# Mixture-of-experts encoder layer on one core: weight units taken four at a time from the fifth column pair on, odd pairs in the other PSUM banks, three units split ahead

## What was changed

From unit 8 on, the passes go over pairs of units: both high, both low, and in the next pair both low, both high. The odd gate/up pairs from the sixth (t = 5) on use the other half of PSUM. The lead is three units where it was two (units 13 to 26). The first eight units of an expert keep their order.

```diff
     def lead(u):
-        return 4 if u < 6 or u >= 30 else 3 if u < 13 or u >= 27 else 2
+        return 4 if u < 6 or u >= 30 else 3
+    PAIRED = 4
+    def up_banks(ex, u):
+        t, kind = divmod(u, 2)
+        return (other_set if t > PAIRED and t % 2 else bank_set)(ex) + 2 * kind
+    def before_in_bank(u):
+        t, kind = divmod(u, 2)
+        return u - (4 if t > PAIRED + 1 else 2)
+    HI, LO = 1, 0
+    def passes():
+        for t in range(PAIRED):
+            yield from ((2 * t, HI), (2 * t, LO), (2 * t + 1, LO), (2 * t + 1, HI))
+        parts = (HI, LO)
+        for u in range(2 * PAIRED, UNITS, 2):
+            if u == UNITS_UP + len(DOWN_PARTS):
+                parts = (HI, LO)
+            for part in parts:
+                yield from ((u, part), (u + 1, part))
+            parts = parts[::-1]
...
-        def up(ex, u):
+        def up(ex, u, part):
...
-            if t >= 1:
-                pe.wait_ge(sum_ready, UNITS_UP * ex + 2 * (t - 1) + kind + 1)
-            elif ex >= 1:
+            if first and t == PAIRED + 1:
+                if ex >= 1:
+                    pe.wait_ge(yr_ready, 4 * ex)
+            elif first and t >= 1:
+                pe.wait_ge(sum_ready, UNITS_UP * ex + before_in_bank(u) + 1)
+            elif first and ex >= 1:
                 pe.wait_ge(yT_ready, 2 * ex - 1)
-            b = bank_set(ex) + 2 * kind
-            for part in (HIGH_LOW, LOW_HIGH)[kind]:
+            b = up_banks(ex, u)
...
+            if not first:
+                mm.then_inc(unit_done, 1)
...
-            if d == 0 and dg == 0 and ex >= 1:
-                pe.wait_ge(yr_ready, 4 * ex)
+            if first and d == 0 and dg == 0:
+                pe.wait_ge(sum_ready, UNITS_UP * ex + UNITS_UP - 2)
...
-            for u in range(UNITS):
-                if u < UNITS_UP:
-                    up(ex, u)
-                else:
-                    down(ex, u)
+            for u, part in PASSES:
+                (up if u < UNITS_UP else down)(ex, u, part)
+                if part == FIRST_PART[u]:
+                    continue
```

More of the change, by code:

```diff
@@ L1947, in other_set @@
         return 4 - bank_set(ex)
+    PAIRED = 4
[16 more added lines that the diff above has]
+            parts = parts[::-1]
+    PASSES = list(passes())
+    FIRST_PART = {u: next(p for v, p in PASSES if v == u) for u in range(UNITS)}
     def shaped(t, u):
@@ L2027, in turn_rows, with down @@
             mm.then_inc(xT_done, 1)
-        HIGH_LOW, LOW_HIGH = (1, 0), (0, 1)
-        def up(ex, u):
+        def up(ex, u, part):
             t, kind = divmod(u, 2)
             n = UNITS * ex + u
-            if t == 0 and kind == 0:
+            first = part == FIRST_PART[u]
+            if first and t == 0 and kind == 0:
                 pe.wait_ge(xl_ready, ex + 1)
-            if t >= 1:
-                pe.wait_ge(sum_ready, UNITS_UP * ex + 2 * (t - 1) + kind + 1)
-            elif ex >= 1:
-                pe.wait_ge(yT_ready, 2 * ex - 1)
-            b = bank_set(ex) + 2 * kind
-            for part in (HIGH_LOW, LOW_HIGH)[kind]:
[L2045 to L2055, removed]
+            if first and t == PAIRED + 1:
[4 more added lines that the diff above has]
+            elif first and ex >= 1:
+                pe.wait_ge(yT_ready, 2 * ex - 1)
+            b = up_banks(ex, u)
+            w, x, width = ((wlo, xb, C2), (whi, xx, 2 * C2))[part]
+            w = shaped(w[n % R_SPLIT], u)
+            pe.wait_ge((lo_ready, hi_ready)[part], n + 1)
+            for i in range(2):
+                for k in range(KD):
+                    mm = pe.matmul(banks(b + i)[:, 0:width], w[:, k, i * P:(i + 1) * P], x[:, k], start=(first and k == 0),
+                                   stop=(not first and k == KD - 1), skip_group_check=True)
+            if not first:
+                mm.then_inc(unit_done, 1)
+        def down(ex, u, part):
             dg, d = divmod(u - UNITS_UP, len(DOWN_PARTS))
@@ L2060, in down @@
             b = (other_set(ex), bank_set(ex))[dg]
-            if d == 0 and dg == 0 and ex >= 1:
-                pe.wait_ge(yr_ready, 4 * ex)
-            if d == 0 and dg == 1:
+            first = part == FIRST_PART[u]
+            if first and d == 0 and dg == 0:
+                pe.wait_ge(sum_ready, UNITS_UP * ex + UNITS_UP - 2)
+            if first and d == 0 and dg == 1:
                 pe.wait_ge(sum_ready, UNITS_UP * (ex + 1))
@@ L2066, in down @@
                     pe.wait_ge(xl_ready, ex + 2)
-            if dg == 0:
+            if first and dg == 0:
                 pe.wait_ge(hl_ready, PAIRS * ex + (c0 + cn + 1) // 2)
[L2069 to L2078, removed]
+            w, x, width = ((wlo, hb, C2), (whi, hx, 2 * C2))[part]
+            w = shaped(w[n % R_SPLIT], u)
+            pe.wait_ge((lo_ready, hi_ready)[part], n + 1)
+            for c in range(cn):
+                for i in range(HD2):
+                    mm = pe.matmul(banks(b + i)[:, 0:width], w[:, c, i * P:(i + 1) * P], x[:, c0 + c],
+                                   start=(first and c0 + c == 0), stop=(not first and c0 + c == M - 1),
+                                   skip_group_check=True)
+            if not first:
+                mm.then_inc(unit_done, 1)
         def turn_outputs(ex, i):
@@ L2122, in copy_low @@
                 act.wait_ge(sum_ready, v - 1)
-            b = bank_set(ex) + 2 * (u % 2)
-            src = banks(b)[:, 0:1024].rearrange("p (i n) -> p i n", i=2)[:, :, C2:2 * C2]
+            src = banks(up_banks(ex, u))[:, 0:1024].rearrange("p (i n) -> p i n", i=2)[:, :, C2:2 * C2]
             nc.scalar.activation(low[u % 2][:], src, ACT.Copy).then_inc(low_ready, 1)
@@ L2235, in add_low @@
                 dve.wait_ge(sil_ready, PAIRS * ex + u // 2)
-            b = bank_set(ex) + 2 * kind
-            src = banks(b)[:, 0:1024].rearrange("p (i n) -> p i n", i=2)[:, :, 0:C2]
+            src = banks(up_banks(ex, u))[:, 0:1024].rearrange("p (i n) -> p i n", i=2)[:, :, 0:C2]
             nc.vector.tensor_tensor((gs, us)[kind][:], src, low[kind][:], ALU.add).then_inc(sum_ready, 1)
```

## The program it belongs to

```python
D_MODEL, D_FF_EXPERT, N_EXPERTS = 1024, 2816, 16        # float32; 2 request groups x 528 tokens, 66 tokens per expert
def expert(args):
    ids, wg, wu, wd = args                              # wg, wu: 1024 x 2816, wd: 2816 x 1024
    xg = xt[ids]
    return (jax.nn.silu(xg @ wg) * (xg @ wu)) @ wd
ye = lax.map(expert, (idx, w_gate, w_up, w_down)) * gate[..., None]
y = jnp.zeros((T, D)).at[idx.reshape(-1)].add(ye.reshape(-1, D))
```

## Where the time went without the edit

| | |
|---|---|
| median of 3 runs | 2394.21 us (2391.99 to 2395.32) |
| profiled execution: time, span | 2391.23 us, 2389.4 us |
| TensorE matmul busy, share of the span | 2297.2 us, 96% |
| VectorE busy | 1898.9 us, 79% |
| ScalarE busy | 1713.6 us, 72% |
| TensorE, VectorE, ScalarE busy from 2000 to 2300 us | 300.00, 277.35, 257.46 us of 300 |
| mean of a whole low split, VectorE (L2209, `wlo`) | 2222 ns |
| mean of a whole high split, ScalarE (L2115, `whi`) | 1859 ns |
| mean of a PSUM copy, ScalarE (L2125, `low`) | 391 ns |
| chain that ended last, TensorE's share | 87% (L2051 41%, L2075 20%) |

### One profiled run, no edit

One profiled execution on the slowest core, in us unless ns is written; L12 is line 12 of the kernel. 1 busy time (PEld: TensorE's weight loads), 2 busy tenths in 40 slices (PEclk: granted clock), 3 DMA queues, 4 the chain that ended last, 5 costly groups with the idle time before them and its releaser, 6 DMA issues.

```text
span 2389.4 us, 52289 instructions
## 1 busy us (share of the span) xinstructions
PE 2297.2 (96%) x22135; PEld 2175.1 (91%) x22135; DVE 1898.9 (79%) x2191; ACT 1713.6 (72%) x2414; POOL 285.2 (12%) x222
## 2 busy tenths in 40 slices
PE   7999999989896799999999999999999999999997
PEld 5778988979675799999999999999999999999997
DVE  5626666547525899998999989999899998999986
ACT  7324545367423588888888888888888888888885
POOL 3322222234210000000000000000000000000000
PEclk9999999999998899999999999999999999999999
DMA  4112111241325699999999999999999999999994
GB/s 132 36 64 86 47 48 48 82 136 64 136 93 203 234 364 353 382 348 366 366 352 380 351 365 370 351 371 359 361 373 351 371 360 352 381 354 369 360 348 133
DMA packets 337885, 633.06 MB, mean 265 GB/s; under 512 B 12652, under 2 KB 66060, under 8 KB 337524
## 3 DMA queue, kind: packets, MB, share of 16 engines
q1 hardware_dynamic: 330132, 611.99, 72.0%
q0 software_dynamic: 7520, 17.73, 3.8%
HBM read 603.72 MB, written 25.89 MB: 263 GB/s over the span
## 4 chain that ended last, share of the span: by engine, by line
PE 87%; issue 4%; DVE 4%; ACT 2%; DMA 1%; POOL 1%; POOLq 0%; ACTq 0%; SPq 0%
PE ps L2051 41%; PE ps L2075 20%; PE ps L688 5%; PE ps L1718 4%; PE ps L781 4%; PE ps L710 4%; PE ps L758 2%; PE ps L1341 1%; PE ps L727 1%; PE ps L2087 1%; PE ps L1325 1%; PE ps L746 1%; PE ps L2026 1%; PE ps L1743 1%; DVE wlo L2209 0%
## 5 line engine op out<-in xcount | busy, mean ns | idle before, releaser
L2209 DVE TENSOR_TENSOR wlo<-raw,whi 128x2048 bf16<-128x2048 f32 (+1 forms) x436 | 962.9, 2222 | 50.7 <-ACT whi L2115 46.6
L2115 ACT ACTIVATE whi<-raw 128x2048 fp32r<-128x2048 f32 (+1 forms) x436 | 804.7, 1859 | 35.2 <-PE ps L2075 35.1
L2051 PE MATMUL ps<-xx,whi 128*128 128x264 f32 x4512 | 594.4, 287 | 4.8 <-DVE xx L2260 4.8
L2051 PEld LDWEIGHTS ps<-xx,whi 128*128 128x128 f32 x4512 | 560.2, 189 | 5.0 <-DVE xx L2260 5.0
L2075 PE MATMUL ps<-hx,whi 128*128 128x264 f32 x2256 | 300.7, 288 | 0.0
L2051 PE MATMUL ps<-xb,wlo 128*128 128x132 bf16 x4512 | 296.7, 220 | 0.0
L2075 PEld LDWEIGHTS ps<-hx,whi 128*128 128x128 f32 x2256 | 281.9, 188 | 0.0
L2051 PEld LDWEIGHTS ps<-xb,wlo 128*128 128x128 bf16 x4512 | 266.3, 97 | 7.2
L2209 DVE TENSOR_TENSOR wlo_last<-raw,whi_last 128x2048 bf16<-128x2048 f32 (+1 forms) x108 | 240.4, 2226 | 11.2 <-ACT whi_last L2115 10.8
L2125 ACT ACTIVATE low<-ps 128x264 f32<-128x264 f32 x352 | 137.5, 391 | 114.7 <-PE ps L2051 104.5
L2115 ACT ACTIVATE whi_last<-raw 128x2048 fp32r<-128x2048 f32 (+1 forms) x108 | 201.4, 1865 | 8.7 <-PE ps L2075 8.7
(11 more groups left out here) (253 smaller groups left out, 3545.5 us busy)
## 6 DMA issues: line engine op xcount, KB each, us to landing
raw<-in_w_gate SPq DMA_DIRECT2D x80, 2048.0 KB, 13.1
raw<-in_w_up SPq DMA_DIRECT2D x80, 2048.0 KB, 10.8
raw<-in_w_down SPq DMA_DIRECT2D x64, 2048.0 KB, 10.9
raw<-in_w_down SPq DMA_DIRECT2D x32, 1536.0 KB, 8.3
raw<-in_w_gate SPq DMA_DIRECT2D x16, 1024.0 KB, 9.1
raw<-in_w_up SPq DMA_DIRECT2D x16, 1024.0 KB, 11.7
vw<-in_w_in SPq DMA_DIRECT2D x28, 256.0 KB, 3.0
w<-in_w_in SPq DMA_DIRECT2D x12, 512.0 KB, 5.4
```

The lines of the kernel that those rows point to most:

```text
L2051: mm = pe.matmul(banks(b + i)[:, 0:width], w[:, k, i * P:(i + 1) * P], x[:, k], start=(first and k == 0), stop=(not first and k == KD - 1) ...
L2115: nc.scalar.activation(shaped(whi[n % R_SPLIT], u), unit_raw(raw, ex, u), ACT.Copy).then_inc(hi_ready, 1)
L2209: nc.vector.tensor_tensor(shaped(wlo[n % R_SPLIT], u), unit_raw(raw, ex, u), shaped(whi[n % R_SPLIT], u).bitcast(F32), ALU.subtract).then_ ...
```

## Measured

Slower: a run takes 1.3% more time than it did.

| | before | after |
|---|---|---|
| median | 2393.10 us (2391.69 to 2395.32, 4 runs) | 2423.26 us (2421.57 to 2425.52, 4 runs) |
| ratio, 95% interval | | 1.0128, 1.0117 to 1.0140 |
| span of the profiled execution | 2389.4 us | 2419.8 us |
| from the low passes of unit 0 to those of the next expert | 98.73 us (1684.68 to 1783.41) | 100.93 us (1700.47 to 1801.40) |
| mean of one expert, 14 stretches from 865 us on | 98.75 us (98.70 to 98.79) | 100.79 us (100.69 to 100.89) |

A forecast was written before the change was run, and what follows sets the result against it. TensorE was taken to bound the experts. New waits of 1.0 to 1.3 us an expert against 0.6 us saved gave 0.4 to 0.7 us, 6 to 11 us in all, slower: 2401 us, range 2383 to 2412.

The forecast's parts named there:

- The waits for VectorE: Gate and up stage: VectorE's low parts come late, 0.8 us of waiting an expert, with some tenths for restarts.
- The bank of unit 9: First pair's second high pass: would start at 1709.70 us, but the sum freeing its banks ends at 1709.87: 0.2 us.
- The saving: TensorE in each expert: 22 switches of kind instead of 34 take away 0.6 us, about 10 us in all.
- the price of a switch: TensorE: a switch of kind costs some 0.05 us, from passes of 2.01 against 1.97 us and 0.96 against 0.90.

## Review

### Why the prediction was right in direction and wrong in size

The forecast was 2401 us, between 2383 and 2412, and slower as the likeliest way; 2423.3 us were measured, against 2393.1 before.

**The main cause was not in the sum.** The larger part of the 30 us comes from the border between two experts. In the new order an expert's last pair of weight units ends with both low passes, so its second-last unit frees its buffers only 0.7 us before the last one. ScalarE and VectorE split units into high and low parts ahead of TensorE, by four units around the border (the lead). So two splits, released almost together, stand in their streams before the copy and sum of the next expert's first unit. The third unit's high pass waits for that sum, and this costs 1.29 us in each of 15 experts, 19 us. With the last pair alone back in unit order the kernel took 2406.0 us where the whole change took 2423.3; with the new order in the down stage alone, gate and up as before, 2412.7 us against 2392.3; and with the new order kept everywhere but a lead of three instead of four around the border, 2404.6 us. The step that failed: the prediction followed the units from the ninth on, put nothing for the border and the first eight units, whose order is unchanged, and did not ask when the buffers of the last pair come free.

**The waits for VectorE were foreseen, and nearly in size.** The prediction said that two units cost VectorE 5.90 us and TensorE about 5.75, that VectorE gets no pause any more, and that a low part comes late where a pair starts with its low passes: 0.8 us an expert by unit 23 (counted from 0), and some tenths for restarts. VectorE's rows show the 5.90 us (sums at 1737.64 and 1743.54 us) and no gap behind the low part of unit 12; TensorE needed 5.80 us (11.60 for four units) when it did not wait. The waits stand at three such pairs, at units 15, 19 and 23. With VectorE's low part of the hidden rows left out and a lead of three, they were gone and the kernel took 2394.3 us (ratio 1.0004, 0.9994 to 1.0013), against 2404.6 us with its full work: 10.3 us, 0.64 us an expert. Its load is the cause, not the fixed length of the chain of copy and splits, since that chain was left as it was.

**The bank of unit 9 was right.** A wait of 0.2 us was predicted for its first pass, which needs the PSUM banks that the sum of unit 7 frees. The pass started 2.19 us after unit 8's where 1.97 us would do: 0.22 us. It was not tried alone.

**The saving was mis-sized: 0.6 us an expert was predicted, and about 0.1 came.** The step that failed is that the difference between a first and a second pass (2.01 against 1.97 us, 0.96 against 0.90) is the price of a switch between high and low passes. It is a shift between neighbours. The low pass just before a switch is the short one; inside a run of four low passes they took 0.95, 0.94 and then 1.89 us for two. Two switches fewer left as much work at 11.60 us that had taken 11.63. The kernel relieved of its late low parts, with 12 switches fewer in every expert and the 0.22 us at unit 9 still in it, took 98.88 us an expert; the kernel before with the same work left out took 98.75. The difference of 0.13 us is 0.1 us less than the wait at unit 9, and that is all the switches gave.

**The sum with the right terms.** 1.29 us times 15, 0.64 and 0.22 times 16, less about 0.1 times 16 for the switches, give 19 + 10 + 4 - 2 = 31 us; measured were 30.2. The prediction had 16 to 21 us of waits less 10 us of saving. The likeliest time of 2401 us and the range up to 2412 us lacked the first term, and counted a saving that is hardly there. The two misses push the same way, so neither hid the other.

**How the trace could have told it.** In the kernel before, the sum of an expert's first unit ended at 1688.23 us, and TensorE wanted its third unit at about 1688.55. A slack of 0.3 us, behind two splits released by the last two units, was there to be read, and the diff moves that release.

The Trainium skill's page "TensorE: Matmul & The Clock Gate", section "Architectural detail: the array is 16× 32×32, not 1× 128×128", says that the queues of ScalarE and VectorE are strictly first in, first out. The trace agrees: VectorE's sum began at 1805.94 us behind a split that began at 1803.74, though the copy it needed had ended at 1803.46. The Trainium skill's page "Perfetto Trace Analysis", section "Optimization Strategy", says that a gap that repeats on the engine that should be saturated can mean too little room in SBUF or PSUM for the next tile. Here it was not the room: with the same buffers, and one split fewer ahead of the sum, the gap of 1.0 us at the third unit closed.

### What to carry to other kernels

When passes are regrouped, list when each unit's last pass ends, and follow what this releases on the other engines, over the border to the next round too: two buffers that come free together put two long jobs ahead of the short one that the matmul engine needs next. A lead that suits evenly spaced releases can be too long for bunched ones; the shorter lead was worth 19 us here. Take the price of a switch from whole runs of equal work, not from the difference of two neighbouring passes.

### What the runs showed of the hardware

Going between fp32r passes (264 columns) and bf16 passes (132 columns) cost TensorE 0.015 us a switch or less: 64 high and 64 low matmuls took 11.60 us in runs of 64, and 11.63 in runs of 32 with two switches more. The granted clock was 1.00 there. A long run went at 122 ns a high matmul (64 in 7.82 us), and 32 low matmuls at 58 ns (1.85 us), with as many weight loads as matmuls in the kernel (22135 of each).
